# An expert weight ring of twenty half blocks in place of ten blocks

## What was changed

Each block is loaded as two halves of 1 MB, in runs of 8 KB, each with a semaphore of its own. TensorE works through a block half by half, with the gate and the up part inside the half, waits for each half and gives each half back. SyncE waits for each half of a slot by itself before it issues the half's load.

```diff
-        w_loaded = [sem(f"w_loaded{i}") for i in range(SLOTS)]
+        w_loaded = [sem(f"w_loaded{i}") for i in range(2)]
+        half_in = [[sem(f"half_in{i}_{k}") for k in range(2)] for i in range(SLOTS)]
...
+            def load_half(e, slot, j, k):
+
+                cols = slice(k * KC * BLK // 2, (k + 1) * KC * BLK // 2)
+                src = gu[:, bass.ds(e, 1), j, cols] if j < 4 else dn[:, bass.ds(e, 1), j - 4, cols]
+                sp.dma_start(ring[:, slot, cols], src.rearrange("p e n -> p (e n)")).then_inc(half_in[slot][k], 16)
+
             def load_block(e, slot, j):
 
-                src = gu[:, bass.ds(e, 1), j, :] if j < 4 else dn[:, bass.ds(e, 1), j - 4, :]
-                sp.dma_start(ring[:, slot, :], src.rearrange("p e n -> p (e n)")).then_inc(w_loaded[slot], 16)
+                for k in range(2):
+                    load_half(e, slot, j, k)
 
             def load_again(before, e, lead, j):
 
                 done = e + before * E
-                if j == 1:
-                    sp.wait_ge(u_ready, done - 1)
-                elif j == 3:
-                    sp.wait_ge(y_ready, done - 1)
-                elif j in (0, 2):
-                    sp.wait_ge(w_used, (done - 1) * (EXPERT_BLOCKS - 2) - (1 if j == 0 else 0))
-                else:
-                    sp.wait_ge(w_used, done * (EXPERT_BLOCKS - 2) - (3 if j == 4 else 2))
-                load_block(e, slot_of(before, lead, j)[0], j)
+                for k in range(2):
+                    back = 2 * j + k - 2 * SLOTS
+                    f, g = done + back // (2 * EXPERT_BLOCKS), back % (2 * EXPERT_BLOCKS)
+                    if g == 7:
+                        sp.wait_ge(u_ready, f + 1)
+                    elif g == 11:
+                        sp.wait_ge(y_ready, f + 1)
+                    else:
+                        sp.wait_ge(w_used, f * (2 * EXPERT_BLOCKS - 2) + (g + 1 if g < 7 else g))
+                    load_half(e, slot_of(before, lead, j)[0], j, k)
...
-                    arrived.append((i * TURNS + (turns + 1 + (NB // 2 if slot < 2 else 0))) * 16)
+                    arrived.append((i * TURNS + (turns + 1)) * 16)
...
                 for j in range(4):
-                    pe.wait_ge(w_loaded[slots[j]], arrived[j])
-                    for part, (dst, ready) in enumerate(banks):
-                        for k in range(2):
+                    for k in range(2):
+                        pe.wait_ge(half_in[slots[j]][k], arrived[j])
+                        for part, (dst, ready) in enumerate(banks):
                             for half in range(2):
                                 c = k * 2 * D + part * D + half * HALF
                                 last = pe.matmul(dst[half * CAP:(half + 1) * CAP, :], xg[:, 2 * j + k, :],
                                                  ring[:, slots[j], c:c + HALF], start=False, stop=j + k == 4,
                                                  skip_group_check=True)
-                        if j == 3:
-                            last.then_inc(ready, 1)
-                    if j < 3:
-                        last.then_inc(w_used, 1)
+                            if j == 3 and k == 1:
+                                last.then_inc(ready, 1)
+                        if not (j == 3 and k == 1):
+                            last.then_inc(w_used, 1)
...
                 for h in range(2):
-                    pe.wait_ge(w_loaded[slots[4 + h]], arrived[4 + h])
                     for c in range(4):
+                        if c % 2 == 0:
+                            pe.wait_ge(half_in[slots[4 + h]][c // 2], arrived[4 + h])
                         for half in range(2):
                             last = pe.matmul(tbank[half * CAP:(half + 1) * CAP, :], ...)
-                    last.then_inc(w_used if h == 0 else y_ready, 1)
+                        if c % 2:
+                            last.then_inc(y_ready if h and c == 3 else w_used, 1)
```

## What the kernel has to compute

```python
def reference(x, mem, ...):
    x = x + hybrid_mixer(rmsnorm(x, norm_mix), w_in, ...)          # mLSTM and differential attention
    x = x + cross_attention(rmsnorm(x, norm_xattn), rmsnorm(mem, norm_mem), wq_x, wkv_x, wo_x)
    x = x + moe(rmsnorm(x, norm_ffn), w_r, b_r, w_gu, b_gu, w_dn, b_dn)
    return rmsnorm(x, norm_final)

def moe(h, ...):                      # 32 experts, the 4 best for each token
    t = h.reshape(256, 1024)
    top_v, top_i = lax.top_k(t @ w_r + b_r, 4)
    combine = sum(one_hot(top_i, 32) * softmax(top_v)[..., None])
    for e in range(32):               # w_gu[e]: 1024 x 2048, w_dn[e]: 1024 x 1024
        gu = t @ w_gu[e] + b_gu[e]
        gate, up = min(gu[:, :1024], 7), clip(gu[:, 1024:], -7, 7)
        y = ((up + 1) * gate * sigmoid(1.702 * gate)) @ w_dn[e] + b_dn[e]
        acc += combine[:, e:e+1] * y
    return acc
```

## The kernel as it stood

| what | value |
|---|---|
| time, median of 3 runs | 1381.4 us (1381.07 to 1382.49) |
| the profiled execution: its own time, its span | 1380.9 us, 1379.1 us |
| TensorE busy, mean granted clock | 1317.1 us (96%), 0.989 |
| VectorE, ScalarE busy | 419.0 us, 359.6 us |
| chain of waits that ended last | PE 67%, DMA 26% |
| packets of the DMA queues | 63183, of them 38558 under 8 KB |
| load of an expert block, issue to landing | 39.7 us (w_gu), 40.3 us (w_dn) |
| TensorE waiting for w_gu blocks after 550 us | 25.0 us in 32 waits |

### One profiled run, no edit

One profiled execution on the slowest core, in us unless ns is written; L12 is line 12 of the kernel. 1 busy time (PEld: TensorE's weight loads), 2 busy tenths in 40 slices (PEclk: granted clock), 3 DMA queues, 4 the chain that ended last, 5 costly groups with the idle time before them and its releaser, 6 DMA issues.

```text
span 1379.1 us, 16859 instructions
## 1 busy us (share of the span) xinstructions
PE 1317.1 (96%) x6898; PEld 695.4 (50%) x6898; DVE 419.0 (30%) x774; ACT 359.6 (26%) x561; POOL 26.9 (2%) x66
## 2 busy tenths in 40 slices
PE   8899999999999999999999999999999999999995
PEld 7799989999888333333333333333333332333331
DVE  5744565666533111211121112111121111211112
ACT  4556556764533111111111112111111111111111
POOL 1000000000010000000000000000000000000000
PEclk9899999999999999999999999999999999999998
DMA  8253544544668799999999999999999999999994
GB/s 271 75 184 126 180 150 146 186 162 159 223 248 347 313 427 430 426 427 428 428 430 428 429 429 428 429 429 428 428 429 428 430 428 429 429 428 429 428 427 183
DMA packets 63183, 470.96 MB, mean 341 GB/s; under 512 B 6565, under 2 KB 6782, under 8 KB 38558
## 3 DMA queue, kind: packets, MB, share of 16 engines
q1 hardware_dynamic: 61692, 469.54, 82.7%
q0 software_dynamic: 240, 0.66, 0.2%
q10 hardware_dynamic: 1202, 0.08, 0.1%
HBM read 469.21 MB, written 1.05 MB: 341 GB/s over the span
## 4 chain that ended last, share of the span: by engine, by line
PE 67%; DMA 26%; DVE 3%; ACT 2%; issue 1%; SPq 0%; ACTq 0%; DVEq 0%
DMA ring<-in_w_gu 26%; PE bank L1214 21%; PE bank L1481 19%; PE bank L1511 12%; PE bank L1425 3%; PE bank L1442 2%; PE bank L1347 1%; PE bank L1434 1%; PE bank L1249 1%; PE bank L1502 1%; PE bank L1473 1%; DVE halves L811 1%; PE bank L1494 1%; ACT halves L572 1%; DMA b_r<-in_b_router 1%
## 5 line engine op out<-in xcount | busy, mean ns | idle before, releaser
L1481 PE MATMUL bank<-ring,mat 128*64 128x512 f32 x2048 | 462.1, 599 | 25.0 <-DMA ring<-in_w_gu 25.0
L1481 PEld LDWEIGHTS bank<-ring,mat 128*64 128x64 f32 x2048 | 138.9, 137 | 327.9 <-issue 269.0
L1214 PE MATMUL bank<-hi,halves 128*128 128x256 f32 x1280 | 234.9, 284 | 2.6 <-DVE lo L835 1.7
L1511 PE MATMUL bank<-ring,work_t 128*64 128x512 f32 x1024 | 226.8, 595 | 0.0
L759 ACT ACTIVATE work<-work 128x512 f32<-128x512 f32 x32 | 20.1, 629 | 719.2 <-DVE work L1128 719.2
L1214 PEld LDWEIGHTS bank<-hi,halves 128*128 128x128 f32 x1280 | 201.1, 192 | 3.6 <-DVE lo L835 2.3
L1214 PE MATMUL bank<-lo,halves 128*128 128x256 f32 x640 | 181.0, 283 | 0.0
L1128 DVE TENSOR_SCALAR work<-bank 128x512 f32<-128x512 f32 x32 | 22.1, 692 | 460.3 <-PE bank L1481 460.3
L811 DVE TENSOR_TENSOR halves<-raw,halves 128x2048 fp32r<-128x2048 f32 x56 | 126.3, 2289 | 58.0 <-ACT halves L572 58.0
L1511 PEld LDWEIGHTS bank<-ring,work_t 128*64 128x64 f32 x1024 | 71.6, 137 | 131.8 <-issue 129.3
L1214 PEld LDWEIGHTS bank<-lo,halves 128*128 128x128 f32 x640 | 122.7, 192 | 0.1
(11 more groups left out here) (243 smaller groups left out, 876.1 us busy)
## 6 DMA issues: line engine op xcount, KB each, us to landing
ring<-in_w_gu SPq DMA_DIRECT2D x128, 2048.0 KB, 39.7
ring<-in_w_dn SPq DMA_DIRECT2D x64, 2048.0 KB, 40.3
raw<-in_w_in SPq DMA_DIRECT2D x16, 2048.0 KB, 7.8
raw<-in_wkv_x SPq DMA_DIRECT2D x4, 2048.0 KB, 8.7
raw<-in_w_branch_m SPq DMA_DIRECT2D x2, 2048.0 KB, 7.8
raw<-in_w_branch_d SPq DMA_DIRECT2D x2, 2048.0 KB, 8.6
raw<-in_w_out SPq DMA_DIRECT2D x2, 2048.0 KB, 7.8
raw<-in_wq_x SPq DMA_DIRECT2D x2, 2048.0 KB, 8.7
```

The lines of the kernel that those rows point to most:

```text
L1214: last = pe.matmul(out, still(a, kk), moving(b, kk), start=kk + a + b == 0, stop=kk == KC - 1 and a == 1)
L1481: last = pe.matmul(dst[half * CAP:(half + 1) * CAP, :], xg[:, 2 * j + k, :], ring[:, slots[j], c:c + HALF], start=False, stop=j + k == 4, ...
L1511: last = pe.matmul(tbank[half * CAP:(half + 1) * CAP, :], work_t[:, c * P + h * CAP:c * P + (h + 1) * CAP], ring[:, slots[4 + h], c * D + ...
```

## On the chip

The kernel now needs 1.0% more time.

| what | before | after |
|---|---|---|
| time, median | 1381.95 us (4 runs, 1381.07 to 1383.12) | 1395.87 us (4 runs, 1395.72 to 1396.9) |
| ratio | | 1.0102, 95% interval 1.0089 to 1.0115 |
| profiled execution: its own time, its span | 1380.9 us, 1379.1 us | 1395.84 us, 1393.8 us |
| DMA queue of SyncE, 500 to 1300 us | 342.58 MB | 337.37 MB |
| last w_gu data at TensorE | 1349.46 us | 1364.03 us |

A forecast was written before the change was run, and what follows sets the result against it. The prediction took the DMA engines to bound the kernel from 480 us on. 1381.4 + 13.6 (lower rate) - 3.3 (two ends: 1.8 and 1.5) = 1391.7, taken down to 1390 us, range 1378 to 1397.

The forecast's parts named there:

- the largest term: Looped weight stream, 879 us long: two 8 KB runs take 1.55% longer than one of 16 KB, adding 13.6 us.
- the DMA engines bound the stream: From 480 us on, the engines move 428 GB/s without a pause; TensorE already waits for loads and cannot hide 13.6 us.
- A fixed cost for each run: On each DMA engine, every contiguous run costs 9.5 ns besides its bytes at 27.2 bytes per ns.
- Shading the sum from 1391.7 to 1390 us: Total time: forecast taken a little below the sum, because the 2 KB window is short and its slices vary.
- The earlier start of the looped stream: Start of the looped loads, before at 470.49 us: the first slot returns after half a block, 1.8 us earlier.
- The shorter end: After the last up and gate load: less TensorE work remains, but the gate's chain stays about 3.4 us; saves 1.5 us.
- More waits and twice the issues: SyncE's load queue: additional waits and doubled issues, 0.33 us each on an idle queue, are off the path.
- The step that failed: End of the weight stream: it was taken as the stream's start plus its bytes over its rate; 879 us grows by 13.6.
- The rival of the prediction: Looped stream: 2 KB loads are slower for their strided source, so the rate stays 428 GB/s; 1378 us, chance of faster 0.2.

## Afterwards

### Why the prediction was right, and what it missed

The prediction was 1390 us, range 1378 to 1397, slower with a chance of 0.7. The kernel went from 1381.95 to 1395.87 us (ratio 1.0102, 1.0089 to 1.0115). The direction, the mechanism and the largest term were right. The change alone is 13.9 us; forecast were 8.6.

The main cause of the slowdown is the shorter run, that is, the piece of a load that lies contiguous in memory: 16 KB before, 8 KB after. With one load of 2 MB a block as before, but made of pieces of 8 KB, the kernel took 1395.83 us, and its queue moved 337.38 MB between 500 and 1300 us. The kernel before moved 342.58 MB, the changed one 337.37 MB. With one load a block and pieces of 4 KB for w_gu, 8 KB for w_dn, it moved 330.73 MB and took 1413.08 us. For each engine these are 9.5 ns and 9.4 ns for each additional run of a block.

Point by point:

- That the DMA engines bound the stream, and TensorE has no slack to hide a lower rate: right. Their busy share is 1.01 before and after, 428 and 422 GB/s.
- A fixed cost for each run, taken from 2 KB and 16 KB packets (386 and 428 GB/s, 9.5 ns): right. A byte of the stream took 1.54% longer (342.58 over 337.37), against 1.55% forecast; over 879 us that is 13.6 us, as forecast. That it fits to the decimal is luck, since the window that gave 386 GB/s was only 5 us long. A second window of 2 KB loads in the kernel before, with the engines as full, moved 402 GB/s (the columns are length, busy us of TensorE, its weight loads, VectorE, ScalarE and GpSimd, granted clock, DMA share, GB/s):

```profile
31.00:35.00 4.00, 4.00 (x36) 4.00 (x36) 3.48 (x9) 0.48 (x2) 0.00 (x0) 1.00 1.04 402
```

  By that one it would be 5.7 ns a run and 8 us. The packet records of the kernel before lie between the two: 84 ns median for 2 KB, 613 for 16 KB, so 27.1 bytes per ns and 8.4 ns fixed. The Trainium skill, "DMA: Bandwidth & Descriptors", Why small descriptors are slow (HBM only), names a fixed overhead per packet of about 3 cycles; the trace agrees that there is one, and the measured size is 9.4 ns a run. Shading the sum from 1391.7 to 1390 us because "its slices vary" was a step in the wrong direction; the fixed cost needed no discount.
- The earlier start of the looped stream, 1.8 us: 2.0 measured (468.50 against 470.49 us).
- The shorter end, 1.5 us: 1.2 measured (6.16 us from the last w_gu data to the first w_dn matmul, against 7.33). It stops there because the gate's chain on VectorE and ScalarE then ends last, as forecast: 3.4 us from the last gate matmul (1365.13 to 1368.57 us).
- More waits and twice the issues are off the path: right for the rate. Twice the loads and completion writes at the same run length moved 337.37 MB against 337.38. The issues did not stay at the 0.33 us that the prediction counted, though: SyncE is held for 1.93 us in most of them, and 12% of the chain is its queue. The earlier return of the buffers isn't the reason, since with whole blocks loaded in runs of 8 KB the median issue took 4.47 us.
- The step that failed: the stream's end was taken as bytes over rate, the same for all engines. A load is complete when the slowest of 16 engines is. Because its issues are slow, SyncE's last one ends at 1346.2 us in place of 1314.7, and its code is larger (the queue that carries it has 18 instruction packets in the whole kernel, 14 before). In the kernel after it then fetches six packets of code among the last loads of the ring, and one engine falls 3.9 us behind the others. With SyncE made to wait for the last load before it goes on, the last w_gu data came 3.1 us earlier and the kernel took 1392.79 us in place of 1395.87.

The span's sum: +13.6 for the rate, -2.0 for the start, +3.1 for the fetches, together 14.7 where the last w_gu data show 14.6 (1349.46 to 1364.03 us). With this 14.6, -1.2 for the shorter end and +1.3 between the issue of the output's store and the end of the span (6.94 to 8.27 us) it is 14.7 us, the difference of the two spans. SyncE's last waits, before and then after, show where the 1.3 us lie:

```profile
SPq L152 <- DMA out<-mat: 3.9, 1, 3.9
SPq L152 <- PEq L152: 1.2, 1, 1.2
```

```profile
SPq L152 <- DMA out<-mat: 3.3, 1, 3.3
SPq L152 <- PEq L152: 3.1, 1, 3.1
```

The output lands sooner after the change; it is TensorE's sequencer (PEq) that ends later, with a last branch of 5.75 us in place of 4.81. This last stretch was 8.4 us with one load a block in runs of 8 KB and 8.1 us with w_gu in runs of 4 KB, so it doesn't come from the second load. Only one execution of the kernel before was profiled, and with 1380.9 us it was 1.0 us faster than the median; whether the 1.3 us belong to the change or to that execution stays open.

The rival of the prediction, that 2 KB loads are slower for their strided source and the rate would stay at 428 GB/s, fell in the form in which it was forecast: the rate is 422 GB/s. But the spacing itself isn't ruled out as a part of the cost. Before, the 128 pieces of a block were 2 MB without a gap in memory. In every kernel with shorter runs the neighbouring pieces start 16 KB apart, so the source has gaps there too. At this same spacing the cost followed the number of runs (9.5 ns each for 8 more, 9.4 ns each for 18.7 more), which speaks for the run; short runs from a source without gaps weren't tried. Nor was it tried what part of the cost belongs to the reading and what to the writing side of a packet.

A question the runs leave partly open is the price of a load by itself at 16 KB runs. The attempt, two loads of 64 partitions each, ran at half the rate (2290.36 us; 1209 ns a packet against 615), which hides it. At 8 KB runs a second load cost nothing that shows. The Trainium skill, "DMA: Bandwidth & Descriptors", Anatomy of one DMA — SWDGE (gpsimd) path, on transfers issued from GpSimd, calls the semaphore write essentially free. For these loads, issued from SyncE, the traces agree: 9 ns for the 4 byte packet and an unchanged rate for twice as many.

### What to carry to other kernels

When a stream keeps the DMA engines full, as this one does, count its runs as well as its bytes. Here each run cost 9.4 ns, so halving 16 KB runs cost 1.5% of the stream (13.6 us), more than finer buffers won at its two ends (3.2 us). The price can be estimated ahead of a change from two packet sizes in the trace of the kernel before: the packet medians gave 8.4 ns here. A finer ring would pay where waiting for whole blocks leaves the loading engines idle; no run here had that case. The end of a stream is set by the slowest DMA engine, which code fetches can hold up.

### What the runs showed of the hardware

- Loads of 64 neighbouring partitions ran at half the rate of loads of 128, though the engines were busy all the time: 218 GB/s against 428, 1209 ns for a packet of 16 KB against 615. Two such loads one behind the other don't make up one of 128.
- The overhead of a run doesn't show as idle time: the busy share was 1.01 to 1.02 at 428, 422 and 414 GB/s. Only the rate, or the packets' durations, tell it.
- Instruction packets share an engine with the weights. Each of the six is an 8 KB packet of some 310 ns, and the ring packet next to it took about 720 ns in place of 314. Together they put that engine 3.9 us behind the others.
- More runs on full engines hold SyncE up in the issue of a load: 1.93 us at the median for 1 MB in runs of 8 KB, 4.47 us for 2 MB in runs of 8 KB, against 0.33 us for 2 MB in runs of 16 KB. On the chain of waits this looks like a slow issuer, though the engines' busy share is 1.01.
